# Splitting query weights and first key blocks on GpSimd during the attention of a streaming encoder step

## The chip, the cores and the metric

The kernel runs on one core of one Trainium2 chip. The metric is the device time of one execution in microseconds (us). A core has five engines that run their own instruction streams and wait for each other by semaphores: TensorE (PE, with its weight loads PEld), VectorE (DVE), ScalarE (ACT), GpSimd (POOL) and SyncE (SP), which here only issues DMA transfers. On-chip data stand in SBUF (128 partitions); products land in PSUM, eight banks of 128x512 float32.

## The reference

One step of a one-layer encoder for 640 rows (512 prompt rows, 8 samples of 16 rows) of width 1024:

```
h = rmsnorm(x);  z = h @ w_in                 # keys, values, queries, latents
o = concat(FoX attention, MLA attention)      # 8 heads each
x = x + o @ w_o
h2 = rmsnorm(x)
q  = h2 @ w_pq                                # 8 heads, 256 features each
s1, s2 = q1 . sub_keys[0], q2 . sub_keys[1]   # 128 keys each
top 16 of s1, of s2, of their sums -> 16 experts e and gates g per head
a  = peer_u[e] . h2 ;  x = x + sum gelu(a) * g * peer_v[e]
y  = rmsnorm(x)
```

There are 128x128 experts, each a row of `peer_u` and of `peer_v` (1024 wide). All inputs and outputs are float32.

## The kernel before

The 640 rows are five tiles of 128. Tiles 0 to 2 are the dense group (`GR[0]`, tag X, 384 rows): for them all 16384 experts are multiplied, 128 blocks of 128 experts, with the gates as a sparse matrix. Tiles 3 and 4 are group 1 (tag Y): their experts' rows are gathered by GpSimd's indirect DMA and multiplied by VectorE. The order of the work on each engine is written out by hand, and an engine does its list in that order.

**Split operands.** A float32 matrix can be written as a rounded part (type F32R) plus the rest. A product is then three rounded matmuls: hi by hi, hi by lo, lo by hi. A plain float32 matmul shows in the trace as two records. Before the change the projections and the dense loop use split operands, while the queries (`queries`, L1300), the output products (L1269) and the products made ahead (`multiply_ahead`, L1404) use plain float32.

**Stages.**
1. Front: `hT`, `wr` and `xs` are loaded; ScalarE rounds (`h_hi`, `wr_hi`), VectorE makes the rests (`h_lo`, `wr_lo`), and TensorE multiplies 23 blocks of projections.
2. Attention over the prompt: 32 units (`scores`, `row_max`, `exponentials`, `normalise`, `transpose_probabilities`, `prompt_values`). GpSimd first prepares masks and `qbd` (up to L660) and then waits for the attention's last copy (`o_copied`).
3. `project_out` for the dense tiles, `norm`, `transpose_h2`; ScalarE copies the turned rows to `h2T`.
4. For each of 8 heads: `queries(0, h)`, `key_scores`, and VectorE's choices of the largest 16; between them the samples' attention.
5. Behind the choices (`gate_values`), `turn_choices` turns gates and key numbers; ScalarE copies them to `gT`, `i1T`, `i2T`. Then the list `later()` interleaves 48 turns of gate sums (`make_gates` on VectorE, `last_two` on GpSimd, `sum_gates` on TensorE, `evict` on ScalarE) with queries and choices of group 1 and with 16 products made ahead, the first block of each turn of the dense loop. The gate matrix goes to memory.
6. `fold_rows` puts the dense tiles' rows into PSUM, the last four products ahead follow, and `h2T` is split into `hh` and `hl`.
7. The dense loop, 128 blocks, and the final norm.

Tiles of SBUF are placed by hand (`AT`), so names at overlapping places must not live at once. TensorE waits for four loads of `w_oX` (`wo_loaded`) before the first output product. SP issues these four, `x2X` and `gffn` when the attention begins:

```
sp.wait_ge(ncs_ready, 1)
load_out_weights(0, range(4))
load_rows(0)
ld(gffn[:], t_in["gffn"]).then_inc(gffn_loaded, 16)
sp.wait_ge(o_copied, PAIRS)
```

Of the kernel before, what the change touches and what calls it, by code (L numbers as in the profile page):

```python
# [7 lines left out]
F32 = mybir.dt.float32  # L8
# [7 lines left out]
P = 128  # L16
# [24 lines left out]
TD = 3  # L41
# [10 lines left out]
TURNS = NTD // PART  # L52
LAST_ORDER = [*range(TD, T), *range(TD)]
AHEAD = TG * GI
BEHIND = 4
IN_LOOP = STEPS - 1

# [44 lines left out]
def peer_step_kernel(nc, t_in, t_out):  # L102
# [4 lines left out]
    with ExitStack() as ctx:  # L107
# [89 lines left out]
        def group(g):  # L197
# [3 lines left out]
            def run(block, skip=0):  # L201
# [13 lines left out]
                tile("x2" + tag, [P, n, D]), tile("h2T" + tag, [P, KD, n * P], at="h2TY" if g else "hl"),  # L215
                [tile(f"wpq{tag}{k}", [P, KD, 2 * P]) for k in range(2)],
# [19 lines left out]
        eidx = tile("eidx", [P, TG * SEL], U32)  # L236

# [21 lines left out]
        ua = [tile(f"ua{k}", [P, KD, P], at=("ub0", "uh0")[k]) for k in range(2)]  # L259
# [5 lines left out]
        ahead = nc.dram_tensor("first_products", [AHEAD, P, NTD], F32, kind="Internal").ap()  # L265
        ps = ctx.enter_context(nc.psum_tensor("ps", [P, 8, 512], F32))
# [37 lines left out]
        hh_ready, hl_ready = sem("hh_ready"), sem("hl_ready")  # L304
# [21 lines left out]
        ss3_ready, rt4_ready, y_ready, y_stored = (  # L326
            sem(n) for n in ("ss3_ready", "rt4_ready", "y_ready", "y_stored"))
# [23 lines left out]
        def probabilities(n, x):  # L351
            return prob[:, (2 * n + x) % 6] if n < FIRST else probS[:, x]

# [35 lines left out]
        def later():  # L389
# [14 lines left out]
            yield "start", 0  # L404
            yield from gates(2)
# [35 lines left out]
        def _(sp):  # L441
            ld = sp.dma_start
            ld(gm[:], t_in["gm"]).then_inc(first_loaded, 16)
            for n in range(2):
                k = slice(n * KD // 2, (n + 1) * KD // 2)
                ld(hT[:, k], t_in["xT"][:, k]).then_inc(x_loaded[n], 16)
            for n, loaded in enumerate((wr_first, wr_loaded)):
                k = slice(n * KD // 2, (n + 1) * KD // 2)
                ld(wr[:, k], t_in["wr"][:, k]).then_inc(loaded, 16)
# [37 lines left out]


# [34 lines left out]
            for h in range(2):  # L523
                load_query_weights(0, h)
# [5 lines left out]
            load_out_weights(1, range(2))  # L530
            for h in range(2, PH):
                sp.wait_ge(pq_done, h - 1)
                load_query_weights(0, h)
                load_keys(h)
                if h > 2:
                    load_values(h - 1)
            sp.wait_ge(pq_done, PH)
# [3 lines left out]

            sp.wait_ge(pv_done, ALL)
            load_rows(1)
            load_query_weights(1, 0)
# [28 lines left out]
            def load_ahead(a):  # L573
                ld(ua[a % 2][:].rearrange("p k e -> p (k e)"), t_in["peer_uT"][STEPS * a]).then_inc(ua_loaded[a % 2], 16)

            load_ahead(0)
            for stage_, x in later():
                if stage_ == "scores" and x + 2 < PH:
                    sp.wait_ge(pq_done, PH + x + 1)
                    load_query_weights(1, x + 2)  # L580
                elif stage_ == "ahead":
                    if x + 1 < AHEAD:
                        if x >= 1:
                            sp.wait_ge(ahead_done, x)
                        load_ahead(x + 1)
                    sp.wait_ge(ahead_copied, x + 1)
                    ld(ahead[x], aout[:]).then_inc(ahead_stored, 16)
                    if x == AHEAD - BEHIND + 1:
# [38 lines left out]
        def _(pool):  # L627
# [88 lines left out]

            pool.wait_ge(o_copied, PAIRS)
# [73 lines left out]
        def _(act):  # L791
# [8 lines left out]

            act.wait_ge(first_loaded, 16)
            for k in range(KD):
                if k % (KD // 2) == 0:
                    act.wait_ge(x_loaded[k // (KD // 2)], 16)
                A(h_hi(k), hT[:, k], ACT.Copy, scale=gm[:, k:k + 1]).then_inc(h_hi_ready, 1)
            for n, (loaded, ready) in enumerate(((wr_first, wr_hi_first), (wr_loaded, w_hi_ready))):
                k = slice(n * KD // 2, (n + 1) * KD // 2)
# [6 lines left out]
            act.wait_ge(dve_chain, 1)  # L814
# [102 lines left out]
            def copy_turned(t):  # L917
                g, at = (0, t) if t < TD else (1, t - TD)
                for q in range(2):
                    act.wait_ge(h2t_done, 2 * t + q + 1)  # L920
                    A(GR[g].h2T[:, 4 * q:4 * q + 4, at * P:(at + 1) * P],
                      ps[:, 4 + q].rearrange("p (c k) -> p c k", c=4), ACT.Copy).then_inc(h2t_copied, 1)
# [65 lines left out]
            for t in range(TD):  # L988
                cols = slice(t * P, (t + 1) * P)
                A(hh[:, :, cols], GR[0].h2T[:, :, cols], ACT.Copy).then_inc(hh_ready, 1)  # L990
            root_norm(TD)
            root_norm(TD + 1)
            for u, dst in enumerate((gT, i1T, i2T)):
                act.wait_ge(selT_done, u + 1)
                A(dst[:], ps[:, 6 + u % 2, 0:NTD], ACT.Copy).then_inc(selT_copied, 1)

            for stage_, x in later():
                if stage_ == "gates":
                    if x >= 1:
                        evict(x - 1)  # L1000
# [50 lines left out]
            for u, t in enumerate(LAST_ORDER[:TG]):  # L1051
                act.wait_ge(ss3_ready, u + 1)
                A(small[:, 45 + t:46 + t], small[:, 40 + t:41 + t], ACT.Sqrt, scale=1.0 / D,
                  bias=eps_col[:, 0:1]).then_inc(rt4_ready, 1)
            for t in range(TD):
                if t < TD - 1:
                    act.wait_ge(dense_done, (TD - 1) * (TG * GI - 1) + t + 1)
                else:
# [4 lines left out]
                  bias=eps_col[:, 0:1]).then_inc(rt4_ready, 1)  # L1063

        @block.tensor
        def _(pe):
# [3 lines left out]
            for n in range(23):  # L1070
                if n >= 4:
                    pe.wait_ge(proj_copied, min(n - 3, 15))
# [10 lines left out]
                for k in range(KD):  # L1083
                    if n == 0:
                        pe.wait_ge(h_split, k + 1)
                        if k == 0:
                            pe.wait_ge(wr_split_first, 1)
# [915 lines left out]
```

## Time and profile before

| | |
|---|---|
| median of 3 runs | 1809.56 us (1808.37 to 1809.66) |
| the profiled execution | 1804.53 us |
| its span, first to last instruction | 1802.7 us |
| mean granted clock of TensorE | 0.987 of full speed |
| PE busy | 1714.2 us (95%) |
| DVE busy | 1549.6 us (86%) |
| POOL busy | 1071.4 us (59%) |
| ACT busy | 714.6 us (40%) |

Busy shares are means over stages with different limits, and TensorE's matmuls overlap, so a busy TensorE is not a TensorE at its peak. Times in the rows are us from the span's start. "L1269" is line 1269 of the kernel before. A name such as `ps<-w_oX,oTX` is output from inputs. In the chain of waits each piece was released by the one ahead of it, followed back from the last instruction.

### The profile page before, as it was taken

Reading aid. Unit: us, or ns where it says so; the run is one execution under the profiler, and the core shown is the slowest. Engines: PE = TensorE matmul, PEld = TensorE weight load, DVE = VectorE, ACT = ScalarE, POOL = GpSimd, SP = SyncE. Lnnn points to the kernel's source line nnn. Section 1 sums busy time; section 2 is a strip of 40 time slices with the busy share of each in tenths; the row PEclk is TensorE's granted clock in tenths of the full one; section 3 lists DMA queues with packets and bytes.
Section 4 is the critical chain, followed back from the end, with each engine's and each line's share of the span. In section 5 each row is a group of like instructions: output and inputs, shape, how many; then the busy total and the mean of one; then the engine's idle time right before and its main releaser. Section 6 shows DMA issues by size and latency. Waiting matters only on the chain.

```text
span 1802.7 us, 27572 instructions
## 1 busy us (share of the span) xinstructions
PE 1714.2 (95%) x8865; PEld 1411.8 (78%) x8865; DVE 1549.6 (86%) x3230; ACT 714.6 (40%) x1189; POOL 1071.4 (59%) x776
## 2 busy tenths in 40 slices
PE   5998989999889999989999999999999999999997
PEld 5884654666477877668988898898889889888986
DVE  3318642499987988979999999999999999999999
ACT  5315640223144434334344334434443433444443
POOL 0004000035464764668887888888888888888883
PEclk9999999999889999999999999999999999999999
DMA  8122112433144546499999999999999999999997
GB/s 326 47 68 98 45 74 103 132 126 112 54 161 150 207 160 209 140 407 413 418 416 418 418 416 418 417 418 417 418 417 416 418 417 418 417 418 418 416 418 300
DMA packets 174412, 526.45 MB, mean 292 GB/s; under 512 B 18672, under 2 KB 56624, under 8 KB 170384
## 3 DMA queue, kind: packets, MB, share of 16 engines
q0 software_dynamic: 73728, 268.47, 36.7%
q1 hardware_dynamic: 75856, 232.05, 33.3%
q10 hardware_dynamic: 24768, 25.17, 4.0%
q8 instruction: 33, 0.54, 0.1%
q14 instruction: 27, 0.22, 0.0%
HBM read 491.63 MB, written 33.98 MB: 292 GB/s over the span
## 4 chain that ended last, share of the span: by engine, by line
DVE 33%; PE 25%; issue 16%; POOL 13%; DMA 6%; ACT 5%; POOLq 1%; DVEq 0%; ACTq 0%; SPq 0%
DVE ubuf L1865 8%; POOL ubuf L707 7%; POOL vbuf L707 6%; DMA ubuf<-in_peer_u,ix 5%; PE ps L1300 4%; DVE x2Y L1886 4%; PE ps L1404 4%; PE ps L1347 3%; DVE ul L1477 3%; DVE x2Y L1890 3%; PE ps L1269 2%; PE ps L1100 2%; PE ps L1102 2%; PE ps L1101 2%; ACT ga L1047 1%
## 5 line engine op out<-in xcount | busy, mean ns | idle before, releaser
L707 POOL DMA_INDIRECT ubuf<-in_peer_u,ix x256 | 430.9, 1683 | 111.1 <-issue 100.3
L707 POOL DMA_INDIRECT vbuf<-in_peer_v,ix x256 | 370.0, 1445 | 78.1 <-issue 78.1
L1865 DVE SCALAR_TENSOR_TENSOR ubuf<-ubuf,h2Y 128x1024 f32<-128x1024 f32 x256 | 303.4, 1223 | 3.4 <-DMA ubuf<-in_peer_u,ix 3.4
L1451 PE MATMUL ps<-hh,uh 128*128 128x384 f32 x896 | 301.1, 336 | 4.3 <-DVE hl L1477 4.3
L1452 PE MATMUL ps<-hl,uh 128*128 128x384 f32 x896 | 301.9, 337 | 0.0
L1433 PE MATMUL ps<-vh,acth 128*128 128x512 f32 x768 | 243.2, 397 | 7.5 <-DVE actl L1477 7.3
L1433 PE MATMUL ps<-vl,acth 128*128 128x512 f32 x768 | 241.0, 395 | 0.0
L1433 PE MATMUL ps<-vh,actl 128*128 128x512 f32 x768 | 240.8, 394 | 0.0
L1451 PEld LDWEIGHTS ps<-hh,uh 128*128 128x128 f32 x896 | 169.0, 189 | 9.8 <-issue 4.9
L1455 PE MATMUL ps<-hh,ul 128*128 128x384 f32 x896 | 175.1, 337 | 0.0
L1452 PEld LDWEIGHTS ps<-hl,uh 128*128 128x128 f32 x896 | 168.9, 188 | 4.8
L1433 PEld LDWEIGHTS ps<-vl,acth 128*128 128x128 f32 x768 | 144.6, 188 | 34.4
L1433 PEld LDWEIGHTS ps<-vh,actl 128*128 128x128 f32 x768 | 144.5, 188 | 34.2
L1433 PEld LDWEIGHTS ps<-vh,acth 128*128 128x128 f32 x768 | 142.1, 189 | 36.6 <-DVE actl L1477 13.5
L1049 ACT ACTIVATE acth<-actv 128x384 fp32r<-128x384 f32 x128 | 67.4, 526 | 251.2 <-DVE actv L1879 251.2
L1890 DVE SCALAR_TENSOR_TENSOR x2Y<-vbuf,wts,x2Y 128x1024 f32 x128 | 164.0, 1281 | 0.0
L1886 DVE SCALAR_TENSOR_TENSOR x2Y<-vbuf,wts,x2Y 128x1024 f32 x128 | 163.8, 1280 | 0.0
L1041 ACT ACTIVATE gelu<-dots 128x2 f32<-128x2 f32 x128 | 26.1, 204 | 343.0 <-DVE ubuf L1865 343.0
L1455 PEld LDWEIGHTS ps<-hh,ul 128*128 128x128 f32 x896 | 158.3, 188 | 0.0
L1477 DVE TENSOR_TENSOR vl<-vb,vh 128x1024 fp32r<-128x1024 f32 x128 | 157.1, 1227 | 0.7 <-ACT vh L1025 0.7
L738 POOL TENSOR_SCALAR asel<-iota,i1T,gT 128x128 f32<-128x128 f32 x96 | 111.3, 1168 | 74.3 <-PE ps L1347 63.9
L1477 DVE TENSOR_TENSOR ul<-ub,uh 128x1024 fp32r<-128x1024 f32 x112 | 137.2, 1225 | 2.4 <-ACT uh L1033 0.6
(364 smaller groups left out, 2992.5 us busy)
## 6 DMA issues: line engine op xcount, KB each, us to landing
vb<-in_peer_v SPq DMA_DIRECT2D x129, 512.0 KB, 6.6
ub<-in_peer_uT SPq DMA_DIRECT2D x113, 512.0 KB, 7.0
gbuf<-gate_matrix SPq DMA_DIRECT2D x68, 384.0 KB
gate_matrix<-stage ACTq DMA_DIRECT2D x12, 2048.0 KB, 8.6
wpqX<-in_wpq SPq DMA_DIRECT2D x8, 1024.0 KB, 5.2
wpqY<-in_wpq SPq DMA_DIRECT2D x8, 1024.0 KB, 5.5
ua<-in_peer_uT SPq DMA_DIRECT2D x16, 512.0 KB, 4.4
w_oX<-in_w_o SPq DMA_DIRECT2D x4, 1024.0 KB, 7.8
```

The lines of the kernel that those rows point to most:

```text
L707: nc.gpsimd.indirect_dma_start(out=dst[slot][:, e, :], out_offset=None, in_=t_in[table], in_offset=bass.IndirectOffsetOnAxis(ix[:, group, ...
L738: ins = nc.gpsimd.tensor_scalar(asel[:, k % RING, j], iota[:], i1T[:, tok:tok + 1], gT[:, tok:tok + 1], ALU.is_equal, ALU.mult)
L1300: last = mm(out[:, c], x.wpq[h % 2][:, k, c * P:(c + 1) * P], x.h2T[:, k, :], start=(k == 0), stop=(k == KD - 1))
L1404: last = mm(ahead_bank(a), ua[a % 2][:, k], GR[0].h2T[:, k], start=(k == 0), stop=(k == KD - 1))
L1433: ins = mm(ps[:, 2 * d + half], a[:, d * P:(d + 1) * P], v[:, half * 512:(half + 1) * 512], start=False, stop=ends_turn and n == 2, skip_g ...
L1451: mm(ps[:, 6 + slot, 0:NTD], uh[slot][:, k], hh[:, k], start=(k == 0), stop=False)
L1452: mm(ps[:, 6 + slot, 0:NTD], uh[slot][:, k], hl[:, k], start=False, stop=False)
L1455: last = mm(ps[:, 6 + slot, 0:NTD], ul[s][:, k], hh[:, k], start=False, stop=(k == KD - 1))
L1477: V.tensor_tensor(low, full, high.bitcast(F32), ALU.subtract).then_inc(done, 1)
L1865: ins = V.scalar_tensor_tensor(out=ubuf[s][:, e], in0=ubuf[s][:, e], scalar=1.0, in1=row(h2Y), op0=ALU.mult, op1=ALU.mult, accum_out=dots[ ...
L1886: V.scalar_tensor_tensor(out=row(x2s), in0=vbuf[s][:, 0], scalar=wts[:, s, 0:1], in1=row(x2s), op0=ALU.mult, op1=ALU.add).then_inc(half_do ...
L1890: V.scalar_tensor_tensor(out=row(x2s), in0=vbuf[s][:, 1], scalar=wts[:, s, 1:2], in1=row(x2s), op0=ALU.mult, op1=ALU.add).then_inc(acc_don ...
```

## The change

1. **Pieces split by GpSimd.** The dense tiles' query weights (8 heads, 16 pieces) and the 16 key blocks of the products ahead are loaded piece by piece (128x1024), rounded and subtracted by GpSimd, and stored to memory as a rounded part and a rest. Three slots of `x2X` and its neighbours hold a piece and its rounded part; the third overlaps `w_oX0`. SP's loop stands where the output weights were loaded; it loads three of these weights and `gffn` inside, and `w_oX0` and `x2X` behind the last stores.
2. **Queries and products ahead** of the dense tiles are three rounded matmuls each instead of one plain float32 matmul, with the parts loaded from memory.
3. **h2 is split at once**: ScalarE copies the turned rows into `hh`, VectorE makes `hl` from PSUM; the split ahead of the dense loop goes.
4. **Front by halves**: loads, rounding and the first four projections go by halves of the contraction; ScalarE does one small copy first.
5. **The order behind the choices**: one product ahead is made before the first gate sums, the third turned matrix has a bank of its own, and the norm of the last tile follows the first gates.
6. The third dense tile's rows go to memory and come back before `fold_rows`; four semaphores become two.

```diff
+PIECE = 1024
+QUERY_PIECES = PH * KD * 2 * P // PIECE
+PIECES = QUERY_PIECES + AHEAD
+SPLIT_SLOTS = 3
...
+        wpql = tile("wpqh", [P, KD, 2 * P], F32R)
+        piece = [tile(f"piece{k}", [P, PIECE], at="x2X", skip=8 * PIECE * k) for k in range(SPLIT_SLOTS)]
+        piece_lo = [tile(f"piece_lo{k}", [P, PIECE], F32R, at="x2X", skip=8 * PIECE * k) for k in range(SPLIT_SLOTS)]
+        piece_hi = [tile(f"piece_hi{k}", [P, PIECE], F32R, at="x2X", skip=8 * PIECE * k + 4 * PIECE) for k in range(SPLIT_SLOTS)]
...
# later()
             yield "start", 0
+            yield from one_ahead(1)
             yield from gates(2)
...
# sync
-            for n in range(2):
+            for n, loaded in enumerate((wr_first, wr_loaded)):
                 k = slice(n * KD // 2, (n + 1) * KD // 2)
                 ld(hT[:, k], t_in["xT"][:, k]).then_inc(x_loaded[n], 16)
-            for n, loaded in enumerate((wr_first, wr_loaded)):
-                k = slice(n * KD // 2, (n + 1) * KD // 2)
                 ld(wr[:, k], t_in["wr"][:, k]).then_inc(loaded, 16)
...
-            sp.wait_ge(s_done, 1)
-            sp.wait_ge(qs_ready, 3)
-            sp.wait_ge(ncs_ready, 1)
-            load_out_weights(0, range(4))
+            for p in range(PIECES + 2):
+                if p >= 2:
+                    sp.wait_ge(piece_rest, p - 1)
+                    sp.wait_ge(piece_stored, 32 * (p - 2))
+                    for half, to in zip((piece_hi, piece_lo), piece_of(list(zip(query_parts, key_parts)), p - 2)):
+                        ld(to, half[(p - 2) % SPLIT_SLOTS][:].bitcast(F32)).then_inc(piece_stored, 16)
+                if p < PIECES:
+                    ld(piece[p % SPLIT_SLOTS][:], piece_of([(flat_queries, first_keys)], p)[0]).then_inc(piece_loaded[p % 2], 16)
+                if p == 5:
+                    sp.wait_ge(s_done, 1)
+                    sp.wait_ge(qs_ready, 3)
+                    sp.wait_ge(ncs_ready, 1)
+                    load_out_weights(0, range(1, 4))
+                    ld(gffn[:], t_in["gffn"]).then_inc(gffn_loaded, 16)
+            sp.wait_ge(piece_stored, 32 * PIECES)
+            load_out_weights(0, range(1))
             load_rows(0)
-            ld(gffn[:], t_in["gffn"]).then_inc(gffn_loaded, 16)
             sp.wait_ge(o_copied, PAIRS)
...
+                load_weight_rests(h - 1)
+                load_rounded_weights(h)
...
# gpsimd, behind qbd
+            for p in range(PIECES):
+                s = p % SPLIT_SLOTS
+                pool.wait_ge(piece_loaded[p % 2], 16 * (p // 2 + 1))
+                nc.gpsimd.tensor_copy(piece_hi[s][:], piece[s][:]).then_inc(piece_rounded, 1)
+                pool.wait_ge(piece_rounded, p + 1)
+                nc.gpsimd.tensor_tensor(piece_lo[s][:], piece[s][:], piece_hi[s][:].bitcast(F32), ALU.subtract).then_inc(piece_rest, 1)
             pool.wait_ge(o_copied, PAIRS)
...
# scalar
-            for t in range(TD):
-                cols = slice(t * P, (t + 1) * P)
-                A(hh[:, :, cols], GR[0].h2T[:, :, cols], ACT.Copy).then_inc(hh_ready, 1)
-            root_norm(TD)
-            root_norm(TD + 1)
             for u, dst in enumerate((gT, i1T, i2T)):
                 act.wait_ge(selT_done, u + 1)
-                A(dst[:], ps[:, 6 + u % 2, 0:NTD], ACT.Copy).then_inc(selT_copied, 1)
+                A(dst[:], ps[:, (6, 7, 4)[u], 0:NTD], ACT.Copy).then_inc(selT_copied, 1)
+            root_norm(TD)
...
# tensor
+            def rounded_queries(h, c, out):
+                cols = slice(c * P, (c + 1) * P)
+                w_hi, w_lo = GR[0].wpq[h % 2], wpql
+                for k in range(KD):
+                    mm(out, w_hi[:, k, cols], hh[:, k], start=(k == 0), stop=False)
+                if h > 0:
+                    for k in range(KD):
+                        mm(out, w_hi[:, k, cols], hl[:, k], start=False, stop=False)
+                if c == 0:
+                    pe.wait_ge(rests_loaded, 16 * (h + 1))
+                for k in range(KD):
+                    last = mm(out, w_lo[:, k, cols], hh[:, k], start=False, stop=(h > 0 and k == KD - 1))
...
                 for k in range(KD):
-                    last = mm(ahead_bank(a), ua[a % 2][:, k], GR[0].h2T[:, k], start=(k == 0), stop=(k == KD - 1))
+                    mm(ahead_bank(a), ua[a % 2][:, k], hh[:, k], start=(k == 0), stop=False)
+                    mm(ahead_bank(a), ua[a % 2][:, k], hl[:, k], start=False, stop=False)
+                pe.wait_ge(ual_loaded[rest_slot(a)], 16 * rest_count(a))
+                for k in range(KD):
+                    last = mm(ahead_bank(a), ual[rest_slot(a)][:, k], hh[:, k], start=False, stop=(k == KD - 1))
...
# vector
+            def split_normed(t):
+                for q in range(2):
+                    part = (slice(None), slice(4 * q, 4 * q + 4), slice(t * P, (t + 1) * P))
+                    dve.wait_ge(h2t_copied, 2 * t + q + 1)
+                    V.tensor_tensor(hl[part], normed_bank(t, q).rearrange("p (c k) -> p c k", c=4), hh[part].bitcast(F32),
+                                    ALU.subtract).then_inc(h2_split, 1)
...
             norm(TD)
-            norm(TD + 1)
...
                     if x < TURNS:
                         make_gates(x)
+                    if x == 0:
+                        norm(TD + 1)
...
-            for t in range(TD):
-                cols = slice(t * P, (t + 1) * P)
-                low_part(hl[:, :, cols], GR[0].h2T[:, :, cols], hh[:, :, cols], hh_ready, t + 1, hl_ready)
```

## Rows read from the trace of the kernel before

**Rows 1.** Chain of waits, whole span: start us, length us, what.

```profile
260.59 27.70 PE ps L1269 x64
...
310.04 12.47 PE ps L1300 x32
...
327.12 10.43 PE ps L1300 x32
```

**Rows 2.** Chain of waits, 500 to 775 us: shares by line, and one piece.

```profile
by line: PE ps L1404 24.9%; PE ps L1347 20.9%; PE ps L1300 15.1%; DVE asel L1755 7.2%; DMA vb<-in_peer_v 5.7%; ACT stage L960 5.2%; DVE bsel L1751 3.4%; PE ps L1395 1.9%; PE ps L1315 1.6%; PE ps L1319 1.4%; DMA ua<-in_peer_uT 1.4%; issue 1.
...
541.45 5.16 PE ps L1404 x16
```

**Rows 3.** Windows, dense loop: us, PE, PEld, DVE, ACT, POOL, PEclk, DMA share, GB/s.

```profile
800.00:1700.00 900.00, 897.56 (x4448) 802.60 (x4447) 894.67 (x1239) 369.72 (x584) 738.88 (x484) 1.00 1.03 417
```

**Rows 4.** Timeline of GpSimd around the attention: start us, length us, what, idle before.

```profile
151.50 3.24 POOL L660 COPY qbd<-fqS 64x128 f32<-64x128 f32 x8
260.57 0.95 POOL L719 MEMSET vn<- 128x1024 f32 x1 [105.82 <-DVE oTY L1610]
```

**Rows 5.** GpSimd's groups by shape: busy us, mean ns of one, idle before.

```profile
L676 POOL TENSOR_TENSOR onehot2X<-onehot2X,i16fX 128x1536 f32<-128x1536 f32 x4 | 19.3, 4831 | 87.3 <-DVE onehot2X L1711 87.3
...
L676 POOL TENSOR_TENSOR onehotX<-onehotX,i16fX 128x1536 f32<-128x1536 f32 x3 | 10.3, 3436 | 0.0
...
L679 POOL TENSOR_TENSOR onehot2X<-onehot2X 128x768 f32<-128x768 f32 x4 | 7.4, 1848 | 0.3
L640 POOL COPY kmT<-zT 32x512 f32<-32x512 f32 x8 | 6.8, 846 | 131.6 <-ACT zS L854 131.2
...
L719 POOL MEMSET vn<- 128x1024 f32 x1 | 1.0, 955 | 105.8 <-DVE oTY L1610 105.8
```

**Rows 6.** DMA issues: count, KB each, median us from issue to landing.

```profile
wpqX<-in_wpq SPq DMA_DIRECT2D x8, 1024.0 KB, 5.2
...
ua<-in_peer_uT SPq DMA_DIRECT2D x16, 512.0 KB, 4.4
...
out_y<-yout SPq DMA_DIRECT2D x5, 512.0 KB, 2.7
...
x2X<-in_xr SPq DMA_DIRECT2D x1, 1536.0 KB, 15.1
```

**Rows 7.** Timeline of SP's queue at the attention's start.

```profile
168.33 1.99 SPq L511 DMA_DIRECT2D w_oX<-in_w_o  x4
170.37 0.44 SPq L483 DMA_DIRECT2D x2X<-in_xr  x1
```

**Rows 8.** Timeline of the front: VectorE, TensorE, ScalarE.

```profile
9.77 6.45 DVE L1486 SCALAR_TENSOR_TENSOR h_lo<-hT,gm,h_hi 128x640 fp32r<-128x640 f32 x8 [7.95 <-ACT h_hi L805]
...
18.27 0.69 PE L1100 MATMUL ps<-wr_hi,h_hi 128*128 128x424 f32 x1 [18.27 <-DVE wr_lo L1477]
...
31.58 3.63 ACT L817 ACTIVATE wk_hi<-wk 128x4096 fp32r<-128x4096 f32 x1 [3.49 <-DMA wk<-in_wk]
```

**Rows 9.** Timeline of TensorE in the dense loop, two rounded matmuls.

```profile
793.11 0.33 PE L1452 MATMUL ps<-hl,uh 128*128 128x384 f32 x1
793.28 0.33 PE L1451 MATMUL ps<-hh,uh 128*128 128x384 f32 x1
```

**Rows 10.** Timeline of VectorE at the first gates.

```profile
496.15 1.21 DVE L1629 TENSOR_TENSOR x2Y<-x2Y,ps 128x1024 f32<-128x1024 f32 x1
...
500.86 1.23 DVE L1751 TENSOR_TENSOR bsel<-iota,i2T 128x1024 f32<-128x1024 f32 x1 [0.38 <-ACT i2T L995]
```

**Rows 11.** Timeline of VectorE at the dense loop's start.

```profile
770.19 3.50 DVE L1477 TENSOR_TENSOR hl<-h2TX,hh 128x1024 fp32r<-128x1024 f32 x3 [5.25 <-PE ps L1404]
...
782.80 0.56 DVE L1879 TENSOR_TENSOR actv<-ga,gbuf 128x384 f32<-128x384 f32 x1 [4.48 <-DMA gbuf<-gate_matrix]
```

**Rows 12.** Timeline of VectorE: the same pair of normalisations at two times.

```profile
362.38 0.63 DVE L1600 TENSOR_SCALAR probS<-probS,stat 128x272 f32<-128x272 f32 x2
...
384.24 2.92 DVE L1600 TENSOR_SCALAR probS<-probS,stat 128x272 f32<-128x272 f32 x2
```

More of the change, by code:

```diff
@@ L352, in probabilities, with piece_of, rest_slot, rest_count @@
             return prob[:, (2 * n + x) % 6] if n < FIRST else probS[:, x]
+        def piece_of(parts, p):
+            h, half = divmod(p, 2)
+            cols = slice(half * PIECE, (half + 1) * PIECE)
+            return [a[h][:, cols] if p < QUERY_PIECES else b[p - QUERY_PIECES] for a, b in parts]
+        def rest_slot(a):
+            return 0 if a < AHEAD - BEHIND else (a - AHEAD + BEHIND) % 2
+        def rest_count(a):
+            return sum(rest_slot(e) == rest_slot(a) for e in range(a + 1))
+        def normed_bank(t, q):
+            return ps[:, (4, 6, 4, 4, 4)[t] + q]
         def late_query_cols(h):
@@ L580, in _ @@
                     load_query_weights(1, x + 2)
+                elif stage_ == "scores" and x == PH - 1:
+                    sp.wait_ge(pq_done, 2 * PH)
+                    ld(x2_third[:], third_rows).then_inc(third_moved, 16)
                 elif stage_ == "ahead":
@@ L1068, in _, with row_products @@
             identb, fmask, nmask = cb[:, 0:P], cb[:, P:2 * P], cb[:, 3 * P:3 * P + DS]
-            for n in range(23):
-                if n >= 4:
-                    pe.wait_ge(proj_copied, min(n - 3, 15))
+            def row_products(n, ks):
+                rows, out = slice(n * P, (n + 1) * P), ps[:, 2 + n % 4, 0:RW]
+                for k in ks:
+                    mm(out, h_hi(k)[:, rows], wr_hi[:, k, :], start=(k == 0), stop=False)
+                    mm(out, h_hi(k)[:, rows], wr_lo[:, k, :], start=False, stop=False)
+                    last = mm(out, h_lo[:, k, rows], wr_hi[:, k, :], start=False, stop=(k == KD - 1))
+                return last
+            pe.wait_ge(wr_split_first, 1)
+            pe.wait_ge(h_split, KD // 2)
+            for n in range(4):
+                row_products(n, range(KD // 2))
+            pe.wait_ge(w_split, 1)
+            pe.wait_ge(h_split, KD)
+            for n in range(4):
+                row_products(n, range(KD // 2, KD)).then_inc(proj_done, 1)
+            for n in range(4, 23):
+                pe.wait_ge(proj_copied, min(n - 3, 15))
                 if n >= 19:
@@ L1298, in queries @@
                         between()
+                    if g == 0:
+                        last = rounded_queries(h, c, out[:, c])
+                        continue
                     for k in range(KD):
@@ L1393, in fold_rows @@
                 pe.wait_ge(ahead_copied, AHEAD - BEHIND)
+                pe.wait_ge(third_moved, 32)
                 for b in range(2 * TD):
[L1395 removed]
+                    rows = GR[0].x2[:, b // 2] if b < 4 else x2_third
+                    mm(ps[:, b], ident[:], rows[:, b % 2 * 512:(b % 2 + 1) * 512], start=True, stop=False,
                        skip_group_check=True).then_inc(x2_folded, 1)
```

117 lines of the change are left out of this document (74 added, 43 removed).

## The prediction, made before the changed kernel ran

> **What bounds the kernel now.** I read the chain of waits first, in order of time, because four stages stand one behind the other and each has its own limit. The attention over the prompt ends when the first output product starts at 260.59 us; two of the three output tiles then take 27.70 us, and queries of 12.47 and 10.43 us follow [rows 1]. The chain from 500 to 775 us comes next: a quarter of it is the products made ahead (L1404), each 5.16 us, a fifth the gate sums (L1347) [rows 2]. From about 360 to 490 us VectorE's choices fill the chain, and no TensorE saving shows there. From about 790 us the dense loop runs with its DMA share at 1.03 and 417 GB/s [rows 3]; nothing in the diff changes that loop. So only what stands before 790 us can move.
>
> GpSimd's timeline is the second view. It ends its preparation at 151.50 + 3.24 = 154.7 us and is then idle for 105.82 us, until the attention's last copy releases L719 [rows 4]. The change puts its new work into this gap, so the question is whether the work fits. The views of DMA issues, GpSimd operations by shape and VectorE's timeline price it.
>
> **The splitting loop: 32 pieces.** Each piece is 128x1024: one load of 512 KB, one GpSimd copy, one GpSimd subtraction, two stores of 512 KB. SP's loop issues the load of piece p only when GpSimd has finished p-2 and the stores of p-3 have landed, behind the two stores of p-2.
>
> GpSimd's price G. The copy lies between 0.96 us (a memset of the same shape) and 1.69 us (twice the 128x512 kind of row, 846 ns for 512 elements); I take 1.3. The subtraction: 1848 ns at 768 elements scales to 2.46 us at 1024 [rows 5]; I take 2.5. With two waits of about 0.1 us, G = 4.0. Below: 3.4. Above: 5.2, if VectorE slows it as it does the product at L676, which takes 4831 ns in the first of two equal shapes and 3436 in the second, 1.41 times [rows 5].
>
> The load's price L. A lone 512 KB load lands in 4.4 us, a 1 MB one in 5.2, a 512 KB store in 2.7 [rows 6]. Here the load is issued some 0.9 us after the two stores (each issue takes about 0.45 us [rows 7]), so L is at least 4.4 + 0.9 = 5.3, and about 6.6 if the stores' bytes go first (5.2 plus one more 512 KB at 1.4). I take 5.5, as the stores' part is likely to be under way by then.
>
> Pace. A load waits for the piece two before it, so two pieces cost L + G = 9.5 us, 4.75 us each. Bytes give a floor: 1.57 MB a piece at 417 GB/s [rows 3] is 3.76 us. The first two loads are early, so the last piece ends 2G + 15(L + G) = 8 + 142.5 = 150.5 us after the start. In the sixth iteration SP also sends three output weights and gffn, 3.67 MB, into the same queue. Today w_oX, x2X and gffn are sent together from 168.33 us, and x2X, 5.77 MB into the queue, lands at 170.37 + 15.1 = 185.5 us: about 380 GB/s after some 2 us [rows 6, 7]. So 9.6 us of queue, of which I charge 8 (0 to 9.6).
>
> Start. The front loads by halves let TensorE begin after four of the eight h_lo slices instead of all, 6.45/2 = 3.2 us, and with the activation's table fetched early a little more: I take 3.7 off the 18.27 us start [rows 8] (0 to 4.5; ScalarE is held by wk_hi from 31.58 for 3.63 us, so the copy that the fifth product waits for is not made before about 35.8, which caps it). TensorE is back to back after that, so GpSimd starts its pieces at 154.7 - 3.7 = 151.0.
>
> End. 151.0 + 150.5 + 8 = 309.5. Then SP waits for the last two stores (2.7 + 1.4 = 4.1), and only then loads w_oX0, 1 MB in 5.2 us: it shares its place with the third slot. The first output product waits for all four w_oX loads, so it starts at 319 instead of 260.6: **+58.4**. Queued behind that wait on TensorE is everything else. Behind the pieces on GpSimd's own queue stand the memset of vn and the sample keys, on SP's x2X, the keys and the query weights; all are wanted only by norm(0), 14 us later, or by the queries and sample scores after 41 us of output products (1.5 times 27.70), and some 9 MB at 380 GB/s land in 24, so they cost nothing more. By the low ends (G 3.4, L 4.9, pace 4.15, no burst) it starts at 292, +31; by the high ends (5.2 and 6.6) at 358, +97.
>
> **The clock.** TensorE now idles before this start. After the short idle before 310.04 the same 32 records took 12.47 against 10.43 us [rows 1]: I add **+2.5**.
>
> **Queries.** Per head 32 records of 128x384 (10.43 us) become 48 rounded ones. Two such matmuls in the dense loop start 0.17 us apart [rows 9], so 48 take 8.4: -2 a head. The first three heads are on the chain before VectorE takes over: **-6** (0 to -8). The rests of a head load while the head before is scored and while the new head's 16 rounded-weight products run; had they no cover, each would cost up to 5.2 us. The six new splits of VectorE lie under output products and the rests' products.
>
> **First gates.** norm(TD+1) starts at 496.15 and the first gate operand at 500.86 [rows 10]; the order is swapped, but the norm then stands before the second gates, and one product ahead fills TensorE's idle time. I take **-2** (0 to -5.8).
>
> **Products ahead.** 24 rounded records at 0.175 us are 4.2 us instead of 5.16: -0.94 each. Ten of the twelve in the gates' stage are on the chain; the others stand where VectorE's pair choices set the end, so the product moved ahead frees no more: **-9.4** (-5 to -12). Each wants 512 KB of rests more, loaded after the product before is copied; the gates between cover 4.4 us.
>
> **Tail.** The last four are paced partly by loads: **-2** (0 to -4). The 3.50 us of hl splits before the loop go, but the first dense step waits for the gate matrix until 782.80 anyway [rows 11], so I give nothing more. The third tile's rows go out to memory and back (512 KB each way) between the output products and the fold, 200 us apart; the merged semaphores add no work: nothing for either.
>
> **Sum.** 58.4 + 2.5 - 6 - 2 - 9.4 - 2 = +41.5. The profiled execution took 1804.53 us (span 1802.7), the runs' median is 1809.56, 5.0 above it. So 1846.0 for a profiled execution and about 1851 for the median; I write 1851.
>
> **A rule weighed against rows.** VectorE's two normalisations of 272 columns take 0.63 us alone and 2.92 while GpSimd works [rows 12]; the attention has 32 such pairs. If each loses 2.3 us, 32 make 74 us: the attention ends near 330 instead of 256, and 11 us later than my 319; as GpSimd rests about 0.75 us in each piece, I expect only part of it, hidden under the loop. The Trainium skill (GPSIMD Engine Reference, Specifications) says that GpSimd shares its SBUF interfaces with VectorE and contends with VectorE instructions that use two ports or two SBUF inputs. By that rule the sum would be about +52, and the trace agrees in kind.
>
> **The rivals.**
> 1. The loop's pace as above gates the output weights (forecast, 1833 to 1870). For it: the order of SP's waits. Chance 0.59.
> 2. The loop runs near the bytes' floor, 3.8 to 4.2 us a piece: start at about 290 to 297, net +13 to +20, about 1826. For it: TensorE's dense loop holds 417 GB/s; against: each load waits for a piece two back. 0.15.
> 3. GpSimd and VectorE hold each other up: G at 5.2 or the attention stretched, start at 340 to 358, net +63 to +80, about 1881. For it: rows 12. 0.16.
> 4. Not slower. The stages save 19.4 and lose 2.5, so the loop may push the start to 277.5 at most: the last piece at 268, 3.65 us a piece from 151 with nothing for the burst. That is below the floor of 3.76. At GpSimd's lowest 3.4 and faster queues the start is near 269 and the time about 1801. 0.05.
> 5. The rounded products save nothing, as VectorE and ScalarE set those stages: only the tail and first gates are kept, +57, about 1866. Against: VectorE's share of that chain is small [rows 2]. 0.05.
>
> **How the numbers follow.** The likeliest is 1851. The low end, 1826, takes in most of the second case, the high end, 1888, the third; below lie 0.1 and above 0.07. 0.2% is 3.6 us, about what three runs can tell from no change. Only case 4 can be within it or faster: faster 0.04, same 0.01, slower 0.95.
>
> **What would show it.** After: GpSimd works from about 151 to 310 us in 64 operations; a TensorE hole of some 30 to 60 us before L1269's successor, released by the w_oX load; VectorE's normalisations near 2 to 3 us a pair; queries at 8.4 us a head, products ahead at 4.2. I am wrong if the hole is missing, if the pieces keep under 3.7 us each, or if the attention itself, not the loads, ends last.

## The result, and the profile after

| | before | after |
|---|---|---|
| median of the runs | 1808.96 us (1806.76 to 1809.66, 4 runs) | 1860.93 us (1858.18 to 1863.31, 4 runs) |
| profiled execution | 1804.53 us, span 1802.7 | 1860.71 us, span 1858.7 |
| ratio | | 1.0289 (1.0271 to 1.0307) |

The change costs 52 us by the medians, 56.2 between the two profiled executions and 56.0 between their spans. The forecast was 1851, in a range of 1826 to 1888.

The chain of waits of the changed kernel, parts of it from the middle of the splitting loop to the output product (start us, length us, what), answers [rows 1]:

```profile
220.65 4.66 DMA query_rests<-piece_lo
225.73 4.43 DMA query_rests<-piece_lo
...
252.97 5.24 DMA piece<-in_peer_uT
259.38 2.46 POOL piece_lo L788
262.69 5.06 DMA piece<-in_peer_uT
...
311.83 5.43 DMA piece<-in_peer_uT
318.44 2.35 POOL piece_lo L788
321.17 3.58 DMA keys_rests<-piece_lo
324.76 4.94 DMA w_oX<-in_w_o
329.74 29.40 PE ps L1349 x64
```

The end of the chain runs piece, last stores, w_oX0, output product, as forecast, but the first output product starts at 329.74 us where 319 was forecast and 260.59 was the start before. TensorE's timeline gives the hole in front of it:

```profile
292.38 2.40 PE L1304 MATMUL ps<-probT,fv 128*64 128x128 f32 x20
329.74 29.40 PE L1349 MATMUL ps<-w_oX,oTX 128*128 128x512 f32 x64 [34.96 <-DMA w_oX<-in_w_o]
```

The attention's last product ends near 295 us, not near 257: it too was stretched, by some 38 us (its last copy is at 295.30), and the loop still outlasts it by 35. GpSimd's timeline, the answer to [rows 4], shows the loop (in brackets: idle before and releaser):

```profile
150.82 1.03 POOL L786 CAST piece_hi<-piece 128x1024 fp32r<-128x1024 f32 x1
151.94 2.66 POOL L788 TENSOR_TENSOR piece_lo<-piece,piece_hi 128x1024 fp32r<-128x1024 f32 x1
...
176.89 1.04 POOL L786 CAST piece_hi<-piece 128x1024 fp32r<-128x1024 f32 x1 [2.16 <-DMA piece<-in_wpq]
...
191.27 1.04 POOL L786 CAST piece_hi<-piece 128x1024 fp32r<-128x1024 f32 x1 [10.91 <-DMA piece<-in_wpq]
...
317.32 1.04 POOL L786 CAST piece_hi<-piece 128x1024 fp32r<-128x1024 f32 x1 [1.53 <-DMA piece<-in_peer_uT]
```

The first piece starts 0.2 us from the forecast. A piece takes GpSimd 1.04 + 2.35 us, nearly its lower bound. From 191.27 to 317.32 there are 25 intervals, 5.04 us each; the one with the three output weights is 14.38, so those cost 9.3. What SyncE waits for, 195 to 320 us (us in total, times, longest):

```profile
SPq L555 <- DMA keys_rests<-piece_lo: 45.6, 15, 4.7
SPq L555 <- DMA query_rests<-piece_lo: 30.9, 10, 3.5
SPq L557 <- POOL piece_lo L788: 6.6, 17, 0.8
```

SyncE stood 76.5 us at L555, the wait for the stores of the piece before, and then 6.6 us for GpSimd. The totals do not tell which of the two sets the pace; that is whichever ends last. In this stretch SyncE sent 24 pairs of stores, and 17 times it still waited for GpSimd, 0.4 us on average, when the stores of the piece before had landed.

The chain tells the turns apart. Where it goes from one store of a rest to the next, as from 220.65 to 225.73, the store wait came last, and a turn is one piece of 4.8 to 6.3 us. Where it goes load, GpSimd, next load, a turn is two pieces, as forecast: from 252.97 to 311.83 there are six such turns of 9.81 us, 4.91 a piece. Of the 25 pieces from 195 us on, 20 are in turns of load plus GpSimd and five in turns of stores. So two limits lie side by side near 5 us, and the forecast had priced one of them.

### The profile page after: what moved, and what is told of

The parts are those of the page before. It is cut to its first block, busy times and chain, and to the rows that moved or that the text cites. A ratio compares the mean times of both kernels' runs of the same rounds, so it can differ in the third digit from the quotient of the medians.

```text
span 1858.7 us, 28300 instructions
## 1 busy us (share of the span) xinstructions
PE 1713.5 (92%) x9121; PEld 1469.7 (79%) x9121; DVE 1582.8 (85%) x3233; ACT 714.2 (38%) x1187; POOL 1181.1 (64%) x840
## 4 chain that ended last, share of the span: by engine, by line
POOL 23%; PE 22%; DVE 20%; issue 18%; DMA 11%; ACT 3%; POOLq 1%; SPq 1%; DVEq 0%; ACTq 0%
POOL ubuf L773 9%; POOL vbuf L773 8%; DVE ubuf L1983 5%; DMA ubuf<-in_peer_u,ix 4%; PE ps L1452 3%; PE ps L1349 3%; DVE x2Y L2004 2%; PE ps L1388 2%; DMA piece<-in_peer_uT 2%; DMA query_rests<-piece_lo 2%; DVE ul L1587 2%; DVE x2Y L2008 2%; POOL piece_lo L788 2%; PE ps L1180 2%; PE ps L1182 2%
## 5 line engine op out<-in xcount | busy, mean ns | idle before, releaser
L773 POOL DMA_INDIRECT vbuf<-in_peer_v,ix x256 | 375.1, 1465 | 78.1 <-issue 77.5
```

The source lines that it names most:

```text
L773: nc.gpsimd.indirect_dma_start(out=dst[slot][:, e, :], out_offset=None, in_=t_in[table], in_offset=bass.IndirectOffsetOnAxis(ix[:, group, ...
```

## The experiments

**Is it the loop alone?** Two runs cut the number of pieces; the first also sets `QUERY_PIECES` to 2 and loads the four output weights together again, behind its three pieces.

```diff
-PIECES = QUERY_PIECES + AHEAD      # 32
+PIECES = QUERY_PIECES + 1          # 3 in the first run, 17 in the second
```

> Only three of the 32 pieces are split (both halves of query head 0's weights and key block 0); all heads then load head 0's rounded weights and rests and all products ahead load key block 0's, so the split of the other weights is left out and their products are of the wrong weights, at the same number of loads and matmuls. Everything else of the change stays. Theory (the split loop alone makes the kernel late; the other edits gain by the shifts read between the two traces: front -4.0, output products +1.7, queries -3.7, first gates +0.6, products ahead -9.6, tail -2.1): the sum is -17, so 1792 us (1787 to 1798), the last attention copy near 257 to 260 and the first output product within 3 us of it. Rival (the rounded products, the extra loads of rests or the new waits cost time themselves and are hidden in the shifts): 1800 or more.

Measured: 1793.6 us (1792.71 to 1795.04), ratio 0.9926 (0.9906 to 0.9945). TensorE's timeline:

```profile
265.06 27.70 PE L1347 MATMUL ps<-w_oX,oTX 128*128 128x512 f32 x64 [0.95 <-DVE oTY L1718]
```

The theory holds: without the loop the other edits make the kernel 13 us faster, and TensorE now waits for VectorE's last copy, not for weights. The attention ended at 264.9 us, though, 5 later than the 257 to 260 expected. In the rotary products just ahead of it VectorE's five 32x512 products between SBUF tiles took 1131 ns each (688 before) and the five of 32x128 873 (291): 5 us, beside just three pieces.

> 17 of the 32 pieces are split: all query weights and key block 0, whose parts all 16 products ahead then load (the split of the other 15 key blocks is left out, their products are of the wrong block). At the pace of 4.97 us with 11 for the burst the loop ends near 246 and the first output weights land near 257, so the loop no longer gates the first output product. Theory A (the loop's end alone is the cause): first output product near 260, time 1792 to 1796. Theory B (GpSimd's subtraction also holds VectorE up, and this shows as soon as the loop is out of the way): the attention is stretched by 38 us over the 28 pieces that lie beside it in the changed kernel, so by about 23 over 17 pieces; last attention copy near 280, first output product near 283, time about 1815 (1808 to 1822).

Measured: 1807.97 us (1803.31 to 1812.98), ratio 1.0004 (0.9992 to 1.0016).

```profile
283.20 27.70 PE L1349 MATMUL ps<-w_oX,oTX 128*128 128x512 f32 x64 [0.95 <-DVE oTY L1720]
```

Theory B came true to the place (283): as soon as the loop is out of the way, the stretched attention is the bound. The time came 7 us below the 1815 expected, at the lower edge of its range; the profiled execution, 1812.98, lies 5 above the median.

**What sets the pace?** One run drops the subtraction and stores the rounded half twice, the next also moves the wait.

```diff
                 nc.gpsimd.tensor_copy(piece_hi[s][:], piece[s][:]).then_inc(piece_rest, 1)
-                nc.gpsimd.tensor_tensor(piece_lo[s][:], piece[s][:], piece_hi[s][:].bitcast(F32), ALU.subtract)
```

> GpSimd only rounds each piece; the subtraction is left out and the rounded half is stored twice (so the rests are wrong), with every load, store and wait as before. Theory (the loop turns once per two pieces through load latency plus GpSimd's time, (6.8 + 3.45) / 2): pace (6.8 + 1.04) / 2 = 3.9 us, 34 us off the loop: first output product near 296, time about 1827. Rival (the ring moves bytes and GpSimd is hidden): pace stays 4.97, time 1860. On VectorE: if only the two-input subtraction holds it up, the last attention copy is back near 258; if the cast does too, in proportion to its 1.04 of 3.4 us, near 268.

Measured: 1856.36 us (1852.94 to 1858.34). GpSimd's casts from 188.36 to 313.56 us are 25 intervals of 5.01 us, against 5.04 with the subtraction, and TensorE's start is

```profile
325.08 15.46 PE L1346 MATMUL ps<-w_oX,oTX 128*128 128x512 f32 x31 [63.09 <-DMA w_oX<-in_w_o]
```

SyncE now waits for stores alone, 195 to 320 us:

```profile
SPq L555 <- DMA keys_rests<-piece_hi: 47.4, 15, 4.4
SPq L555 <- DMA query_rests<-piece_hi: 31.6, 10, 3.4
```

The 3.9 us that my theory gave did not come: 2.4 us of GpSimd's time per piece, taken out, changed the pace by 0.03. This does not take GpSimd out of the changed kernel's loop, whose chain runs through it. It shows that a second limit stands right behind, at 5.01, and holds when the first is gone. The rival's number came, but bytes and the store wait both give it.

```diff
+            stored = lambda p: sp.wait_ge(piece_stored[p % 2], 32 * (p // 2 + 1))
...
                     sp.wait_ge(piece_rest, p - 1)
-                    sp.wait_ge(piece_stored, 32 * (p - 2))
...
-                        ld(to, half[(p - 2) % SPLIT_SLOTS][:].bitcast(F32)).then_inc(piece_stored, 16)
+                        ld(to, half[(p - 2) % SPLIT_SLOTS][:].bitcast(F32)).then_inc(piece_stored[p % 2], 16)
+                if 3 <= p:
+                    stored(p - 3)
                 if p < PIECES:
                     ld(piece[p % SPLIT_SLOTS][:], piece_of([(flat_queries, first_keys)], p)[0]).then_inc(piece_loaded[p % 2], 16)
```

> As the run with casts alone (the subtraction is left out and the rounded half stored twice), but each piece's two stores are issued before SyncE waits for the stores of the piece ahead of it; that wait now stands between the stores and the next load, with a semaphore for each parity. Theory (SyncE's wait for the stores of the piece before, 4.4 us from issue to landing plus the issues, sets the pace of 4.9 us): the next bound is the ring of three slots, (0.8 + 5.4 + 1.1 + 4.4) / 3 = 3.9 us, so the loop ends 31 us earlier, the first output product near 295 and the time near 1827 us. Rival (the transfers themselves are the bound: 1.5 MB in 4.9 us, 320 GB/s, is what loads and stores side by side get): pace 4.8 to 5.0 and 1852 to 1858 us again.

Measured: 1839.01 us (1835.91 to 1840.57), first output product at 303.81, pace 4.31 us (25 intervals, 186.00 to 293.77). One turn of its chain, and the windows of this run (us, PE, PEld, DVE, ACT, POOL, PEclk, DMA share, GB/s):

```profile
250.74 5.63 DMA piece<-in_peer_uT
...
256.43 1.05 POOL piece_hi L788
...
257.86 5.75 DMA keys_rests<-piece_hi
263.62 5.46 DMA piece<-in_peer_uT
```

```profile
200.00:260.00 60.00, 51.34 (x462) 33.02 (x460) 38.13 (x112) 35.70 (x100) 14.22 (x14) 1.00 0.99 356
260.00:300.00 40.00, 0.00 (x0) 0.00 (x0) 0.00 (x0) 0.00 (x0) 11.70 (x17) 0.50 0.97 365
```

One wait moved, and 17 us were gone: with casts alone the store wait, not the bytes, was the pace. What is left is the ring of three slots that the expectation names: load, cast, store, and the load that waits for this store. From 211.36 to 288.73 the chain makes six such turns of 12.9 us, 4.30 a piece, where 11.7 and 3.9 were expected. Loads and stores each take longer here, with the DMA share at 0.97 to 0.99 and 356 to 365 GB/s for two stores beside one load. My floor of 3.76 us came from 417 GB/s in a stage that mostly loads [rows 3]; for this mix an estimate from 356 to 365 GB/s is 4.3 to 4.4. The Trainium skill (DMA: Bandwidth & Descriptors, Where 436 GB/s comes from) gives about 358 GB/s as a core's limit at HBM, half of what two cores share. Here one core runs, and the dense loop's 417 lies above that figure, so it is no ceiling and does not explain this run.

No run moves the wait and keeps the subtraction. In the changed kernel load plus GpSimd alone make 4.91 us a piece, so there the move by itself should bring little (an estimate: 0.13 us a piece, 4 us over 30).

**How does GpSimd hold VectorE up?** VectorE's normalisations of 256 columns in the attention (busy us, mean ns), before, and after with the maxima that read PSUM:

```profile
L1600 DVE TENSOR_SCALAR prob<-prob,stat 128x256 f32<-128x256 f32 x16 | 4.9, 350 | 0.3
```

```profile
L1710 DVE TENSOR_SCALAR prob<-prob,stat 128x256 f32<-128x256 f32 x16 | 20.7, 1337 | 0.3
...
L1701 DVE TENSOR_REDUCE stat<-ps 128x1 f32<-128x512 f32 x16 | 10.5, 683 | 4.5 <-PE ps L1252 4.0 <-PE ps L1261 0.5
```

All 64 normalisations took 21.9 us before and 49.7 after; the maxima of 512 columns stayed at 683 ns (689 before). With the ten rotary products ahead of them (32x512: 1448 ns instead of 688, 32x128: 704 instead of 291) that is 34 of the 38 us. TensorE's granted clock was lower there as well, 0.86 from 205 to 260 us against 1.00 before. The timelines of VectorE and GpSimd in the changed kernel, laid side by side, show how the normalisations were held up:

```profile
227.31 2.87 DVE L1710 TENSOR_SCALAR prob<-prob,stat 128x256 f32<-128x256 f32 x2
...
237.90 3.25 DVE L1710 TENSOR_SCALAR prob<-prob,stat 128x384 f32<-128x384 f32 x2
```

```profile
227.70 2.34 POOL L788 TENSOR_TENSOR piece_lo<-piece,piece_hi 128x1024 fp32r<-128x1024 f32 x1
...
238.60 2.34 POOL L788 TENSOR_TENSOR piece_lo<-piece,piece_hi 128x1024 fp32r<-128x1024 f32 x1
```

Each of these pairs ends 0.1 to 0.2 us after the subtraction beside it has ended (230.18 after 230.04, 241.15 after 240.94), and the subtractions keep their 2.34 us. That is a wait for an instruction's end, and its length should follow the length of GpSimd's instruction:

```diff
-nc.gpsimd.tensor_tensor(piece_lo[s][:], piece[s][:], piece_hi[s][:].bitcast(F32), ALU.subtract)
+for q in range(4):
+    cols = slice(q * PIECE // 4, (q + 1) * PIECE // 4)
+    ins = nc.gpsimd.tensor_tensor(piece_lo[s][:, cols], piece[s][:, cols], piece_hi[s][:, cols].bitcast(F32), ALU.subtract)
```

> Each subtraction is issued as four of 256 columns, same bytes and same results. Theory (a VectorE instruction between SBUF tiles waits until GpSimd's running subtraction has ended): the longest wait falls from 2.35 us to about 0.65, the stretch of the attention from 38 us to 12 to 18, last attention copy near 270 to 275; the loop itself gets slower by half of four instructions' overhead, 0 to 0.2 us a piece, so the time stays at 1861 to 1868. Rival (the two engines share bandwidth, whatever the size of an instruction): last copy stays near 295.

Measured: 1868.23 us (1867.09 to 1875.85), ratio 1.035 (1.0321 to 1.038). The attention's last copy is at 266.38 us instead of 295.3, earlier than expected; a piece's subtraction now takes GpSimd four times 747 ns, 0.64 more than whole, the pace is 5.25 instead of 5.04, and the first output product starts at 336.32. So a slower GpSimd does slow the loop, though a faster one did not speed it up.

```profile
L790 POOL TENSOR_TENSOR piece_lo<-piece,piece_hi 128x256 fp32r<-128x256 f32 x128 | 91.7, 747 | 2.6
```

```profile
L1713 DVE TENSOR_SCALAR prob<-prob,stat 128x256 f32<-128x256 f32 x16 | 9.6, 639 | 0.3
```

GpSimd's subtractions were busy longer (91.7 us) than as whole ones (32 times 2.35), yet VectorE lost 12.5 us on its normalisations instead of 27.8: length of one instruction, not use of bandwidth. With the casts alone the 64 took 24.9 us and the last copy came at 262.5. The Trainium skill (SBUF — State Buffer, SBUF: two separate sides) states it so: the port pair that the two engines share is an exclusive lock for a whole instruction, and the loser blocks. The attention agrees: 1337 ns beside whole subtractions, 639 beside quarters, 350 alone. One row further down, beside a mask, departs from it.

> The run with 17 pieces (query weights and key block 0; the split of the other 15 key blocks is left out), with each subtraction in four of 256 columns. Theory (half the bytes fit under the attention, and short GpSimd instructions take most of VectorE's wait away): the loop ends near 250, the last attention copy near 266, the time 1793 to 1797 us, 12 to 15 below the run with whole subtractions. Rival (what the attention lost there is bandwidth, or the clock): the copy stays near 280 and the time near 1808.

Measured: 1794.83 us (1794.28 to 1795.56), ratio 0.9932 (0.9917 to 0.9948); with whole subtractions it was 1807.97. The first output product starts at

```profile
263.71 27.70 PE L1352 MATMUL ps<-w_oX,oTX 128*128 128x512 f32 x64 [0.95 <-DVE oTY L1723]
```

19.5 us earlier than with whole ones, same pieces, same bytes.

**The front alone.** The kernel before, with the change's edits of the front's loads, ScalarE, VectorE and TensorE; ScalarE's:

```diff
-for k in range(KD):
-    if k % (KD // 2) == 0:
-        act.wait_ge(x_loaded[k // (KD // 2)], 16)
-    A(h_hi(k), hT[:, k], ACT.Copy, scale=gm[:, k:k + 1]).then_inc(h_hi_ready, 1)
 for n, (loaded, ready) in enumerate(((wr_first, wr_hi_first), (wr_loaded, w_hi_ready))):
+    act.wait_ge(x_loaded[n], 16)
+    for k in range(n * KD // 2, (n + 1) * KD // 2):
+        A(h_hi(k), hT[:, k], ACT.Copy, scale=gm[:, k:k + 1]).then_inc(h_hi_ready, 1)
```

> The kernel before with one part of the change alone: front loads, roundings, splits and the first four row products by halves of the contraction. Theory (its gain of 3.5 to 4.0 us at the end of the projections is kept through the attention, as nothing waits for a transfer there): 3.5 to 4.0 us below before, ratio 0.9978 to 0.9981. Rival (the gain is lost in a later wait, as GpSimd's masks hold VectorE up in the same stretch): within 1 us of before.

Measured: 1804.35 us (1800.54 to 1807.3), ratio 0.9985 (0.9976 to 0.9994). In the profile the first output product starts 3.4 us earlier than before:

```profile
257.21 13.11 PE L1282 MATMUL ps<-w_oX,oTX 128*128 128x512 f32 x30 [0.95 <-DVE oTY L1623]
```

So the gain arrives; the median has 2.3 of it, and the interval holds the 3.5 expected.

**The first gates.**

```diff
 norm(TD)
+norm(TD + 1)
...
-                    if x == 0:
-                        norm(TD + 1)
...
 root_norm(TD)
+root_norm(TD + 1)
...
-                    if x == 0:
-                        root_norm(TD + 1)
```

> The changed kernel with ScalarE's and VectorE's work for the fifth row block's norm put back ahead of the first gates, results unchanged. Theory (the reordering only moved that work, with its 1.28 us table load, from ahead of the first gate operand to between the first and the second gates): the first gate operand comes 2 to 3 us later, the stretch from it to the first query product of the second group shrinks from 15.8 to 12 to 13, and the end moves by less than 1 us either way. Rival (the new order gained the 2 us predicted and something else lost them): the end is 2 us later than in the changed kernel.

Measured, one execution: 1860.97 us, span 1858.2 against 1858.7. TensorE's timeline in the changed kernel (turned choices, first gate sum, first query product of the second group), then in this run:

```profile
560.19 0.49 PE L1437 MATMUL ps<-ident,gateX 128*128 128x128 f32 x3
...
567.58 2.78 PE L1452 MATMUL ps<-asel,bsel 128*128 128x128 f32 x16 [2.08 <-DVE asel L1865]
...
580.73 7.07 PE L1388 MATMUL ps<-h2TY,wpqY 128*128 128x256 f32 x32
```

```profile
558.64 0.55 PE L1436 MATMUL ps<-ident,gateX 128*128 128x128 f32 x3 [0.54 <-DVE gateX L1848]
...
570.26 3.76 PE L1451 MATMUL ps<-asel,bsel 128*128 128x128 f32 x16 [6.23 <-DVE asel L1864]
...
579.53 7.07 PE L1387 MATMUL ps<-h2TY,wpqY 128*128 128x256 f32 x32
```

With the norm first the gate sum comes 11.6 us behind the turned choices instead of 7.4, and the queries 20.9 behind them instead of 20.5. The order moves work from one side of the first gate to the other; it gains 0.4 us there and nothing at the end, as far as one execution of each tells.

**A version that uses this.** Key blocks alone are split beside the attention, with the quarters of above; query weights and the first group's queries stay F32, and no product ahead stands before the first gates. ScalarE's and VectorE's new lines are in their branches for the gates:

```diff
-QUERY_PIECES = PH * KD * 2 * P // PIECE
+QUERY_PIECES = 0
...
+                    if 1 <= x <= TD:
+                        cols = slice((x - 1) * P, x * P)
+                        A(hh[:, :, cols], GR[0].h2T[:, :, cols], ACT.Copy).then_inc(hh_ready, 1)
...
+                    if TD < x <= 2 * TD:
+                        t = x - TD - 1
+                        cols = slice(t * P, (t + 1) * P)
+                        low_part(hl[:, :, cols], GR[0].h2T[:, :, cols], hh[:, :, cols], hh_ready, t + 1, hl_ready)
...
-            yield from one_ahead(1)
```

> A version built from what the runs showed, which computes the whole reference: of the 32 pieces only the 16 key blocks are split beside the attention, each subtraction in four of 256 columns; query weights stay F32 and so do the first group's queries; the normed activations are rounded by ScalarE beside the first gates and their rests taken by VectorE in place beside the fifth to seventh, ahead of the first product ahead. The front by halves, the rounded products ahead and the shorter tail of the change stay. Theory: the loop ends near 245, so nothing waits for it; front -3.5, attention stretched by 6 to 7 as with 17 pieces in quarters (first output product +3 against before), products ahead -9.6, tail -2.1, the moved roundings and subtractions 0 to +3.3: the sum is -5.4 to -8.7, time 1798 to 1801 us, ratio 0.995 to 0.997. Rival (the roundings and subtractions in the gate stage, where VectorE is busy nine tenths of the time, cost more than the products ahead give): 1806 or more.

Measured: 1797.65 us (1794.66 to 1798.2), ratio 0.9949 (0.9935 to 0.9962): half a per cent below before, 63 us below after, and just under the 1798 to 1801 expected.

```profile
259.56 27.70 PE L1335 MATMUL ps<-w_oX,oTX 128*128 128x512 f32 x64 [0.95 <-DVE oTY L1685]
...
735.39 3.60 PE L1465 MATMUL ps<-x2X,ident 128*128 128x512 f32 x8
```

The start is 1.0 us earlier than before's 260.59, where 3 later was expected; the fold at 735.39 is 8.4 earlier than before's 743.78, so the products ahead keep 7.4 of their 9.6; by difference the moved roundings cost about 2.

## Why the prediction was right, and where it was not

Direction, place and the end of the chain were right, the net cost was not: +41.5 forecast, +56.0 measured. By its own terms, measured as shifts between the two profiled executions:

| term | forecast | measured | from |
|---|---|---|---|
| first output product | +58.4 | +69.15 | 260.59 to 329.74 |
| the clock, 64 output products | +2.5 | +1.7 | 27.70 to 29.40 |
| queries | -6 | -3.7 | turned choices 493.03 to 560.19: +67.16 |
| first gates | -2 | +0.6 | query product 512.93 to 580.73: +67.8 |
| products ahead | -9.4 | -9.6 | fold 743.78 to 802.03: +58.25 |
| tail | -2 | -2.2 | end of the span: +56.0 |

TensorE's rows of before for the middle of the table, and the fold after (the other two of after stand in the run on the first gates):

```profile
493.03 0.49 PE L1332 MATMUL ps<-ident,gateX 128*128 128x128 f32 x3
...
512.93 7.07 PE L1300 MATMUL ps<-h2TY,wpqY 128*128 128x256 f32 x32
...
743.78 5.32 PE L1395 MATMUL ps<-x2X,ident 128*128 128x512 f32 x12
```

```profile
802.03 3.60 PE L1502 MATMUL ps<-x2X,ident 128*128 128x512 f32 x8
```

- **Pace, the step that failed.** "A load waits for the piece two before it, so two pieces cost L + G = 9.5 us, 4.75 us each." Such turns are there, and from 252.97 us on they are all the chain shows, at 9.81 us. The term L was too small: 0.84 us for the stores' issues and 5.4 from the load's issue to its landing are some 6.3, not 5.5. G was too large, 3.45 instead of 4.0, which hid most of that. And the wait for the stores of p-3, which I had read, was not priced. It stands ahead of the stores of p-2, so it binds one turn to the store pair of the turn before: 4.4 us for the rests' store plus the issues. It came last for five of 25 pieces, and the casts-only run shows it alone, at 5.01. Together the two make 5.04 a piece; over 30 pieces 5.04 instead of 4.75 is 8.7 of the 10.75 us by which the start missed. That the number was near is in part luck: the errors of L and G had opposite signs, and the limit that I left out happened to lie beside the one that I had.
- **Burst.** 8 charged, 9.3 measured, no run of its own. Start of the pieces (151.0 against 150.8) and the way from the last piece to the first product (9.5 against 9.0) were right.
- **Rival 2's floor** was priced from a stage of loads. Even with the wait moved and the subtraction left out the loop takes 4.31 us a piece, so it could not have run at 3.8.
- **Rival 3 and the rule.** VectorE was held up as the rule has it, GpSimd hardly (subtractions of 2.34 to 2.45 us, the first 2.66). The attention ended at 295.6, between my 256 without and 330 with a loss of 2.3 us on every pair; the loss was 27.8 us over 32 pairs. It hid under the loop, as argued, and the run with 17 pieces shows it deciding once the loop ends early. A row of before, which I did not use, showed it at the attention's own start, where GpSimd's 5.68 us mask at 144.74 held a 32x128 product for 3.73 us that takes 0.28 alone. The product ended at 148.83, though, and the mask at 150.42, so this hold was shorter than GpSimd's instruction; why stays open. VectorE's timeline, before:

```profile
141.76 0.28 DVE L1578 TENSOR_TENSOR qmS<-probT 32x128 f32<-32x128 f32 x1
...
145.10 3.73 DVE L1578 TENSOR_TENSOR qmS<-probT 32x128 f32<-32x128 f32 x1
```

- **Queries.** The matmuls are as forecast: 48 records in 8.4 us a head. At the third head's scores, where the chain leaves TensorE, the shift is 64.56 us (359.58 before, 424.14 after), 6.3 less than the 70.85 that it was behind the first output products. So three heads gave what they should. Behind that point 2.6 us were lost, in a stretch where the chain after stands on VectorE's choices and GpSimd's decoding (`onehot2X`); which of them lost it stays open.

```profile
359.58 0.59 ACT scbX L939
```

```profile
424.14 0.59 ACT scbX L1012
...
437.38 4.84 POOL onehot2X L742
```

- **First gates.** The 2 us were counted where the first gate starts; the norm that moved behind it delays the next step as much. **Products ahead and tail** were right to 0.2 us. **Rival 5** fell with them; **rival 4** needed 3.65 us a piece, below what even the stores-first run reached.

## What to carry to other kernels

In a ring of load, compute and store, write down for every wait which transfer it binds to which, in program order, and price every ring that they close, not only the likeliest. Here two lay side by side: load plus compute over two pieces (4.9 us a piece), and a wait for the last turn's stores placed ahead of this turn's stores (5.0). Taking 2.4 us out of the first gave nothing until the wait was moved, and that then gave 17 us; the whole loop was not run with the wait moved. An engine's total time at a wait does not say that this wait sets the pace; the one that ends last in each turn does. Price background work on GpSimd by the length of its single instruction against VectorE's short SBUF instructions, and cut it small. Before hiding bytes behind a stage, multiply: 32 pieces of 1.57 MB at 360 GB/s are 140 us, and the attention had 105; half of them fit, and that half paid.

## What the runs showed of the hardware that was not expected

- GpSimd's cast from F32 to rounded F32 takes 1.04 us for 128x1024, less than half of the subtraction (2.34), and in quarters the subtraction takes 2.99 instead of 2.34.
- Cutting GpSimd's instruction in four took 29 us off the attention beside it (last copy 295.3 to 266.4) while GpSimd itself worked longer.
- Two 512 KB stores beside one load hold 356 to 365 GB/s at a DMA share of 0.97 to 0.99, against 417 in the dense loop.
- With only three pieces the attention still ended 8 us later than the front's gain alone would have it (264.9 against 256.9); VectorE's products between SBUF tiles explain 5. The other 3 are two waits of VectorE for TensorE, 1.77 and 1.26 us: TensorE had stood idle for VectorE's held-up products (3.54 us, the mask; 2.12 us, a subtraction), and its next four matmuls took 3.75 and 3.12 us instead of 1.88, at a granted clock of 0.50 from 145 to 149 us, the lower of its two levels (1.2 of 2.4 GHz), and 0.61 from 164 to 167.
